# Reordered blocks and openings, deeper expert loads, and a last stage that loads all rows at once and sums six tiles on TensorE

## The chip, the cores and the metric

One core of a Trainium2 chip runs the kernel. The metric is the device time of one execution in microseconds (us); the time before is the median of three runs. All times on a timeline count from the start of the profiled span. The engines are named as the profile names them: PE (TensorE, with PEld its weight loads), DVE (VectorE), ACT (ScalarE), POOL (GpSimd) and SP (SyncE, which here only issues DMAs).

## The reference

One step of a hybrid attention encoder layer, in fp32, over 1072 tokens (16 learned meta tokens, 1024 prompt rows, 32 sample rows with a past of 2048 keys), with model width 1024. Cut to its steps:

```python
xn = rms_norm(h, norm_mix_g)
sb_q, sb_k, sb_v, df_q, df_k, df_v = split(xn @ w_in)        # 6 x 512 columns; df q and k with partial rotary
mix = concat(stick_breaking(sb_q, sb_k, sb_v), diff_attention(df_q, df_k, df_v, lam, subln_g))
h = h + mix @ w_out
xf = rms_norm(h, norm_ffn_g)
group = argmax(xf @ w_group + b_group)                        # 1 of 4
top2 of the group's 8 experts by xf @ w_router + b_router     # gates = group prob * normalised top-2 probs
h = h + sum over the 2 experts of gate * (silu(xf @ w_gate) * (xf @ w_up)) @ w_down    # 32 experts, D_EXPERT 256
y = rms_norm(h, final_norm_g)                                 # meta rows dropped
```

The outputs are y for prompt and sample rows and the new k and v rows of both attention kinds.

## The kernel before

`build` runs seven stages one after the other, each a `Block` of its own in which every engine has its own program: `project` (L185), `attend` (L590), `stacked` (L1034), `mix_out` (L1469), `route` (L1835), `experts` (L2037) and `combine` (L2332). Tokens lie in NT = 9 tiles: eight full ones of 128 rows (FULL = 8) and a last one of 48 (32 sample rows and 16 prompt rows). Where products need fp32 accuracy a matrix is split into a high part `_hi` and a remainder `_lo`, and three products are summed; elsewhere a plain fp32 product is used.

**project.** PE makes 12 blocks of 256 columns. `KINDS` (L193) gives their order, sb q, k, v, then df q, k, v, which is also the order of the columns of w_in (L295). A unit is one block for one tile. ACT copies each product from PSUM to `nat` (or to `vtail`, `vnew` for the last v tile, L347 and L348), DVE applies the rotary to df q and k (`rope`, L449, four operations from L460), PE transposes q and k units (`transpose_qk`, L563, called for the unit before, L584), DVE keeps the transposes (`keep_qT`, L466), and POOL stores the new k and v rows to the outputs (L405 to L414). DVE ends with a chain of six small operations for lambda (L519 to L527).

**stacked** handles the 48-row tile against its past. At its end SP waits for all results (`o_kept`), issues ten stores of the mix rows to `mix_scratch` (L1157, L1158, and eight at L1162) and waits for them. The eight and a part of L1158 hold the 16 prompt rows, which are ready early in the stage.

**mix_out** adds mix @ w_out to h, tile by tile. For tile t, ACT takes the squares of the attention heads (`sub`, L1607), POOL the roots (L1577, L1578), DVE normalises (L1676), PE transposes (L1772), ACT and DVE make the high and low parts (`keep_T`, L1617 and L1685), and PE multiplies (`outputs`, L1776, products at L1789), in two halves of 512 columns. w_out is split in four pieces by ACT (L1615) and DVE (L1682), `split_w(0)` to `split_w(3)`; the left half was loaded earlier, the right half is one load (L1548). The first 512 columns of the mix of tile 0 to 7 are already transposed, in `mixT_sb`; only the last 512 need the transposes.

**route** picks the experts and lists their tokens in tiles of 128; its small exponents pass between DVE and ACT over four semaphores. SP meanwhile loads the first three experts.

**experts.** A loop over at most 48 token tiles (33 here), each of one expert. POOL copies the tile's token indices (L1826) and gathers its rows by an indirect DMA (`gather_tile`, L1829); PE transposes them (L2145); ACT and DVE split the weights (`split_gu` L2221 and L2298, `split_down` L2229 and L2286); PE makes gate and up (L2163, L2172), transposes the hidden rows (L2152) and makes down (L2187); ACT keeps y (L2246) and POOL scatters it to `expert_rows` (L2117). SP's loads of 1 MiB each, gate, up and down, go to rings of four (`w_gu`) and five (`w_dn`) slots; each load waits until the last but one has landed, so two are in flight:

```python
for last_but_one, tiles_in, sem_in, dst, src in ((up_in, t, gate_in, gu5[:, ds(t % GRING, 1), 0], wg),
                                                 (down_in, t, up_in, gu5[:, ds(t % GRING, 1), 1], wu),
                                                 (gate_in, t + 1, down_in, dn4[:, ds(t % DRING, 1)], wd)):
    sp.wait_ge(last_but_one, tiles_in * 16)
```

Before a tile's three loads SP waits for the down product of four tiles earlier (`y_full`, L2100), which frees the slots; load 5, the first of the loop, so needs down(0). POOL's order in the loop is gather t, then scatter t-3, and PE's is gate and up of t, transposes of t+1, down of t-1.

**combine.** For each of nine tiles SP loads the two expert rows per token (`y1`, `y2`, 512 KB each, three buffers each, L2360). DVE adds them to h with the gates (L2415, L2419), ACT sums the squares (L2432), POOL takes the root (L2374, L2377), DVE scales into one of two `o` buffers (`finish`, L2408), and POOL issues the output store (`store`, L2383 to L2388), in the order root(t), store(t-1). DVE's order is the sum of t, then `finish(t-1)`; from tile 2 on it waits for the store that frees its buffer. At its end POOL also waits for all the stores of project (`g["stores"]`).

Of the kernel before, what the change touches and what calls it, by code (L numbers as in the profile page):

```python
# [22 lines left out]
P = 128  # L23
# [161 lines left out]
def project(nc, A, g, st, sb, sem):  # L185
# [7 lines left out]
    KINDS = [("sb", "q"), ("sb", "k"), ("sb", "v"), ("df", "q"), ("df", "k"), ("df", "v")]  # L193
# [83 lines left out]
    def _(sp):  # L277
# [12 lines left out]
        def load_w(b, half):  # L290
# [4 lines left out]
            sp.dma_start(w[w_slot(i)], w_dram[:, chunks(half), BW * b:BW * b + BW]).then_inc(w_in[i % 4], 16)  # L295
# [123 lines left out]
    def _(dve):  # L419
# [77 lines left out]
        for u, (b, t) in enumerate(units):  # L497
# [11 lines left out]
            if u == first_unit[2]:  # L509
# [5 lines left out]
                red.then_inc(lam_sum, 1)  # L515

# [14 lines left out]
    def _(pe):  # L531
# [502 lines left out]
def stacked(nc, A, g, st, sb, sem):  # L1034
# [88 lines left out]
    def _(sp):  # L1123
# [32 lines left out]
        sp.wait_ge(o_kept, NJ)  # L1156
        sp.dma_start(g["mixd"][top:top + NS, 0:512], mix8[0:NS, 0:512]).then_inc(mix_stored, 16)  # L1157
        sp.dma_start(g["mixd"][top:NTOK, 512:D], mix8[:, 512:D]).then_inc(mix_stored, 16)  # L1158
        for p in range(HP):
            for half in range(2):  # L1160
# [3 lines left out]
                    .then_inc(mix_stored, 16)  # L1164
        sp.wait_ge(mix_stored, 160)
# [287 lines left out]
def load_expert(sp, nc, A, g, e):  # L1453
# [15 lines left out]
def mix_out(nc, A, g, st, sb, sem):  # L1469
# [33 lines left out]
    r_full, r_kept = sem(st, "r_full"), sem(st, "r_kept")  # L1503
# [24 lines left out]
    def _(sp):  # L1528
# [7 lines left out]
        def load_x(t):  # L1536
# [11 lines left out]
        sp.dma_start(w[1][:, :, :], A["w_out"][0].rearrange("(c p) n -> p c n", p=P)[:, :, 512:D]) \  # L1548
            .then_inc(g["w_out_in"], 16)
# [52 lines left out]
    def _(act):  # L1602
# [59 lines left out]
    def _(dve):  # L1662
# [802 lines left out]
```

## Time and profile before

| what | us |
|---|---|
| median of 3 runs (1334.17 to 1347.03) | 1338.39 |
| profiled execution | 1336.64 |
| its span on the core | 1334.8 |
| project | 0 to 357 |
| attend | 359 to 626 |
| stacked | 626 to 722 |
| mix_out | 722.7 to 871 |
| route | 871 to 907 |
| experts | 907.5 to 1282 |
| combine | 1282.1 to 1334.8 |

The page gives the busy time of each engine over the span: PE 1126.8 us (84%), DVE 721.1 (54%), ACT 588.4 (44%), POOL 320.1 (24%). A stretch of the span can be asked for by itself; then each engine's busy time and number of instructions in it, the granted TensorE clock (1.00 is 2.4 GHz, 0.50 is 1.2 GHz), the mean busy share of the 16 DMA engines and the GB/s they moved are listed. A row of a timeline has the start, the duration, the engine and line, what is written from what, and in brackets how long the engine was idle before and what released it. A suffix q on an engine (SPq, POOLq) is its queue of instructions that are not counted as work, DMA issues above all. A row of waits has who waited for whom, the sum, how often and the longest.

### The profile page before, as it was taken

How to read it: one execution, taken by the hardware profiler on the slowest of the kernel's cores; microseconds unless marked ns; L12 is line 12 of the kernel's file. 1: busy time of each engine (PE TensorE's matmuls, PEld its weight loads, DVE VectorE, ACT ScalarE, POOL GpSimd, SP SyncE). 2: the span in 40 equal slices, each digit the busy share in tenths (PEclk: the TensorE clock that was granted, in tenths of full speed). 3: DMA queues.
4: the chain of work that ended last, by engine and by line, in shares of the span. 5: the costliest groups of instructions: out<-in, count | busy, mean ns of one | idle time of the engine just before them, and what ended most of it. 6: DMA issues, size and time to landing. Idle time of an engine off the chain costs nothing. (4 is left out here: it accounts for less than half of the span.)

```text
span 1334.8 us, 22637 instructions
## 1 busy us (share of the span) xinstructions
PE 1126.8 (84%) x8231; PEld 910.4 (68%) x8231; DVE 721.1 (54%) x1296; ACT 588.4 (44%) x1090; POOL 320.1 (24%) x438
## 2 busy tenths in 40 slices
PE   5999999999679999997884999837999989888810
PEld 4999999999546666665564788635767767666600
DVE  4432114431156777774552554385778767766636
ACT  4421221121135676764542322105777766666512
POOL 1101210112122334673000211102222222222224
PEclk9999999999879999998987899957999999999955
DMA  5312221121230000002854431076999989988455
GB/s 182 117 35 71 75 87 43 56 73 59 83 132 9 9 10 10 17 10 70 299 157 152 131 113 44 32 289 239 340 334 330 337 315 326 324 317 314 178 198 212
DMA packets 76158, 204.64 MB, mean 153 GB/s; under 512 B 13657, under 2 KB 34393, under 8 KB 67632
## 3 DMA queue, kind: packets, MB, share of 16 engines
q1 hardware_dynamic: 60416, 168.46, 36.2%
q0 software_dynamic: 15664, 35.09, 7.3%
q8 instruction: 55, 0.90, 0.3%
q14 instruction: 23, 0.19, 0.0%
HBM read 183.97 MB, written 37.09 MB: 166 GB/s over the span
## 5 line engine op out<-in xcount | busy, mean ns | idle before, releaser
L559 PE MATMUL psP<-w_hi,xn_hi 128*128 128x256 f32 (+1 forms) x864 | 248.4, 288 | 3.5 <-DVE xn_lo L444 2.0
L559 PE MATMUL psP<-w_lo,xn_hi 128*128 128x256 f32 (+1 forms) x864 | 243.0, 281 | 0.0
L559 PE MATMUL psP<-w_hi,xn_lo 128*128 128x256 f32 (+1 forms) x864 | 242.1, 280 | 0.0
L559 PEld LDWEIGHTS psP<-w_hi,xn_hi 128*128 128x128 f32 (+1 forms) x864 | 156.6, 181 | 4.6 <-DVE xn_lo L444 2.4
L559 PEld LDWEIGHTS psP<-w_lo,xn_hi 128*128 128x128 f32 (+1 forms) x864 | 156.8, 182 | 0.0
L559 PEld LDWEIGHTS psP<-w_hi,xn_lo 128*128 128x128 f32 (+1 forms) x864 | 156.6, 181 | 0.0
L2298 DVE TENSOR_TENSOR gu_lo<-w_gu,gu_hi 128x768 fp32r<-128x768 f32 x132 | 120.2, 952 | 60.3 <-ACT gu_hi L2221 60.3
L2221 ACT ACTIVATE gu_hi<-w_gu 128x768 fp32r (+1 forms) x132 | 104.3, 844 | 96.2 <-DMA w_gu<-in_w_up 56.3
L355 ACT ACTIVATE nat<-psP 128x256 f32<-128x256 f32 (+1 forms) x104 | 40.0, 385 | 233.9 <-PE psP L559 233.9
L2286 DVE TENSOR_TENSOR down_lo<-w_dn,down_hi 128x1024 fp32r<-128x1024 f32 x66 | 77.9, 1222 | 37.8 <-ACT down_hi L2229 36.0
L973 DVE TENSOR_TENSOR_SCAN E<-E,edge 128x257 f32<-128x257 f32 (+7 forms) x32 | 82.0, 2562 | 20.5 <-POOL E L715 20.5
L2172 PE MATMUL psG<-gu_hi,xg_hi 128*128 128x512 f32 x198 | 81.3, 411 | 0.0
L720 POOL TENSOR_TENSOR rZ<-Z,minus_one 128x2 f32<-128x2 f32 x32 | 54.0, 1688 | 109.8 <-ACT Cb L931 109.8
L2172 PE MATMUL psG<-gu_hi,xg_lo 128*128 128x512 f32 x198 | 77.9, 393 | 0.0
L2172 PE MATMUL psG<-gu_lo,xg_hi 128*128 128x512 f32 x198 | 77.3, 390 | 0.0
L2163 PE MATMUL psG<-w_gu,xgT 128*128 (+1 forms) x132 | 65.2, 617 | 12.7 <-DVE hid L2281 9.6
L803 PE MATMUL psZd<-kT_df,qT_df 64*128 64x352 f32 (+9 forms) x224 | 52.4, 548 | 21.2 <-DVE Cb L994 11.4
L2229 ACT ACTIVATE down_hi<-w_dn 128x1024 fp32r (+1 forms) x66 | 66.2, 1060 | 0.0
L1789 PE MATMUL psYm<-wo_hi,mT_hi 128*128 128x512 f32 (+1 forms) x144 | 59.0, 410 | 2.7 <-issue 2.7
L2187 PE MATMUL psYe<-down_hi,hT_hi 128*128 128x512 f32 x132 | 55.1, 417 | 5.5 <-DVE hT_lo L2291 4.9
L1789 PE MATMUL psYm<-wo_lo,mT_hi 128*128 128x512 f32 (+1 forms) x144 | 57.3, 398 | 0.0
L1789 PE MATMUL psYm<-wo_hi,mT_lo 128*128 128x512 f32 (+1 forms) x144 | 57.3, 398 | 0.0
(319 smaller groups left out, 2350.4 us busy)
## 6 DMA issues: line engine op xcount, KB each, us to landing
w_gu<-in_w_gate SPq DMA_DIRECT2D x33, 1024.0 KB
w_gu<-in_w_up SPq DMA_DIRECT2D x33, 1024.0 KB, 7.4
w_dn<-in_w_down SPq DMA_DIRECT2D x33, 1024.0 KB, 7.5
w<-in_w_in SPq DMA_DIRECT2D x18, 512.0 KB, 3.5
y<-expert_rows SPq DMA_DIRECT2D x16, 512.0 KB, 6.4
Kc<-in_cache_sb_k SPq DMA_DIRECT2D x4, 1024.0 KB, 6.5
Vc<-in_cache_sb_v SPq DMA_DIRECT2D x8, 512.0 KB, 7.9
Kc<-in_cache_diff_k SPq DMA_DIRECT2D x4, 1024.0 KB, 9.3
```

The source lines that it names most:

```text
L559: last = nc.tensor.matmul(psP[0:m, u % NPS, 0:BW], x[:, c, tok], y[b % 2][:, c, :], start=first, stop=final)
L720: nc.gpsimd.tensor_tensor(rZ[:, 2 * j:2 * j + 2], Z[:, 2 * j:2 * j + 2], minus[:, :], ALU.pow) \
L803: last = nc.tensor.matmul(psZd[:, h, 0:b - a], g["qT_df"][d, r, m0:m0 + P], g["kT_df"][d, r, a:b], start=True, stop=(b <= m0))
L973: nc.vector.tensor_tensor_scan(u[:, ::-1], u[:, ::-1], edge[:, EDGE - n:EDGE + n + 1], 1.0, ALU.mult, ALU.max).then_inc(scanned, 1)
L1789: last = nc.tensor.matmul(psY[0:m, t % 2, 512 * n:512 * n + 512], x[t % 2][:, c, 0:m], y[n][:, c, :], start=first, stop=final)
L2163: nc.tensor.matmul(out, xgT[:, c, :], gu5[:, ds(slot, 1), :, c, :], start=(c == 0), stop=False)
L2172: last = nc.tensor.matmul(psG[:, :].rearrange("p (g f) -> p g f", g=2), x[:, k, :], w[:, half, :, c, :], start=False, stop=final)
L2187: last = nc.tensor.matmul(psY[:, n, :], x[:, c, :], w[:, c, 512 * n:512 * n + 512], start=first, stop=final)
L2221: nc.scalar.activation(gh[:, half:half + 1, x], gu5[:, ds(slot, 1), x, c:c + HALF, :], ACT.Copy).then_inc(gh_ready, 1)
L2229: nc.scalar.activation(dh[:, c:c + 1, :], dn4[:, ds(slot, 1), c, :], ACT.Copy).then_inc(dh_ready, 1)
L2286: nc.vector.tensor_tensor(dl[:, c:c + 1, :], dn4[:, ds(slot, 1), c, :], dh[:, c:c + 1, :].bitcast(F32), ALU.subtract).then_inc(dl_ready, 1)
L2298: nc.vector.tensor_tensor(gl[:, half:half + 1, x], gu5[:, ds(slot, 1), x, c:c + HALF, :], gh[:, half:half + 1, x].bitcast(F32), ALU.subtra ...
```

## The change

The change has seven parts.

1. **project**: the order of blocks becomes sb q, k, v, df k, df v, df q. A new list `COLUMNS` keeps where each kind's columns lie in w_in. Since the last unit is now a q unit, PE transposes it after the loop and DVE keeps it before the lambda chain.
2. **stacked**: nine of the ten last stores wait only for the second result, and one store, of the 32 sample rows whole, waits for all.
3. **Expert loads** (`load_expert` and `load` in `experts`): each load waits for the previous load of the same kind, so that three are in flight.
4. **mix_out**: the right half of w_out comes in two loads; tile 0's ready half is split first, and PE begins with its products (`outputs(0, 0, 0)`) ahead of the transposes of tile 0; ACT's and DVE's opening orders follow.
5. **route**: four semaphores become two.
6. **experts**: POOL copies the token indices before it waits for the transposes of the last tile, and ACT splits w_down ahead of keeping y.
7. **combine**: 18 y tiles have a buffer each and are loaded without waits, in five groups with a semaphore each; the stores are issued by SP after all loads, from four `o` buffers; tiles 1, 2, 4, 5, 7 and 8 are summed by PE with 128x128 diagonal matrices of the gates (made by ACT from `ident`), in three PSUM buffers, and DVE adds that sum to h in one operation. POOL only takes roots.

The diff, cut to its core:

```diff
@@ -190,7 +190,8 @@
-    KINDS = [("sb", "q"), ("sb", "k"), ("sb", "v"), ("df", "q"), ("df", "k"), ("df", "v")]
+    COLUMNS = [("sb", "q"), ("sb", "k"), ("sb", "v"), ("df", "q"), ("df", "k"), ("df", "v")]
+    KINDS = [("sb", "q"), ("sb", "k"), ("sb", "v"), ("df", "k"), ("df", "v"), ("df", "q")]
@@ -292,7 +293,8 @@
                 sp.wait_ge(w_lo_ready, before[-1] + 1)
-            sp.dma_start(w[w_slot(i)], w_dram[:, chunks(half), BW * b:BW * b + BW]).then_inc(w_in[i % 4], 16)
+            col = 512 * COLUMNS.index(kind_of(b)) + BW * (b % 2)
+            sp.dma_start(w[w_slot(i)], w_dram[:, chunks(half), col:col + BW]).then_inc(w_in[i % 4], 16)
@@ -513,6 +515,7 @@
                 red.then_inc(lam_sum, 1)
+        keep_qT(len(units) - 1)
@@ -582,6 +585,7 @@
                 transpose_qk(u - 1)
+        transpose_qk(len(units) - 1)
@@ -1153,15 +1157,16 @@
         top = FULL * P
-        sp.wait_ge(o_kept, NJ)
-        sp.dma_start(g["mixd"][top:top + NS, 0:512], mix8[0:NS, 0:512]).then_inc(mix_stored, 16)
-        sp.dma_start(g["mixd"][top:NTOK, 512:D], mix8[:, 512:D]).then_inc(mix_stored, 16)
+        sp.wait_ge(o_kept, 2)
+        sp.dma_start(g["mixd"][top + NS:NTOK, 512:D], mix8[NS:LAST, 512:D]).then_inc(mix_stored, 16)
         for p in range(HP):
...
                     .then_inc(mix_stored, 16)
+        sp.wait_ge(o_kept, NJ)
+        sp.dma_start(g["mixd"][top:top + NS, :], mix8[0:NS, :]).then_inc(mix_stored, 16)
         sp.wait_ge(mix_stored, 160)
@@ -1456,12 +1461,13 @@
     if e >= 1:
-        sp.wait_ge(g["up_in"], 16 * e)
+        sp.wait_ge(g["gate_in"], 16 * e)
     sp.dma_start(gu[:, e % GRING, 0], A["w_gate"][0, e].rearrange("(p c) f -> p c f", c=KC)).then_inc(g["gate_in"], 16)
     if e >= 1:
+        sp.wait_ge(g["up_in"], 16 * e)
+    sp.dma_start(gu[:, e % GRING, 1], A["w_up"][0, e].rearrange("(p c) f -> p c f", c=KC)).then_inc(g["up_in"], 16)
+    if e >= 1:
         sp.wait_ge(g["down_in"], 16 * e)
-    sp.dma_start(gu[:, e % GRING, 1], A["w_up"][0, e].rearrange("(p c) f -> p c f", c=KC)).then_inc(g["up_in"], 16)
-    sp.wait_ge(g["gate_in"], 16 * (e + 1))
     sp.dma_start(dn[:, e % DRING], A["w_down"][0, e].rearrange("(c p) n -> p c n", p=P)).then_inc(g["down_in"], 16)
@@ -1545,8 +1552,9 @@
         sp.dma_start(gsub[:, :], A["subln_g"].broadcast_to([P, DFV])).then_inc(gsub_in, 16)
-        sp.dma_start(w[1][:, :, :], A["w_out"][0].rearrange("(c p) n -> p c n", p=P)[:, :, 512:D]) \
-            .then_inc(g["w_out_in"], 16)
+        for c, done in ((slice(0, 4), w_right_in), (slice(4, 8), g["w_out_in"])):
+            sp.dma_start(w[1][:, c, :], A["w_out"][0].rearrange("(c p) n -> p c n", p=P)[:, c, 512:D]) \
+                .then_inc(done, 16)
@@ -1611,8 +1619,14 @@
             n, c = i // 2, slice(4 * (i % 2), 4 * (i % 2) + 4)
-            act.wait_ge(g["w_out_in"], 16 * (n + 1))
+            if i == 2:
+                act.wait_ge(w_right_in, 16)
+            else:
+                act.wait_ge(g["w_out_in"], 16 * (n + 1))
             nc.scalar.activation(wh[n][:, c, :], w[n][:, c, :], ACT.Copy).then_inc(w_hi_ready, 1)
+
+        def keep_sticks(t):
+            return nc.scalar.activation(mh[t % 2][:, 0:4, :], g["mixT_sb"][:, :, P * t:P * t + P], ACT.Copy)
@@ -1620,7 +1634,8 @@
                 t = use[1]
-                nc.scalar.activation(mh[t % 2][:, 0:4, :], g["mixT_sb"][:, :, P * t:P * t + P], ACT.Copy)
+                if t >= 1:
+                    keep_sticks(t)
                 nc.scalar.activation(mh[t % 2][:, 4:8, :], psT[:, 1, :].rearrange("p (c m) -> p c m", c=4),
@@ -1639,13 +1654,14 @@
+        keep_sticks(0).then_inc(first_kept, 1)
         split_w(0)
+        sub(0)
         split_w(1)
-        sub(0)
         keep_T(("m", 0))
         split_w(2)
+        split_w(3)
         sub(1)
-        split_w(3)
@@ -1687,7 +1703,7 @@
                 dve.wait_ge(T_act, u + 1)
-                for n in range(2):
+                for n in range(1 if use[1] == 0 else 0, 2):
                     c = slice(4 * n, 4 * n + 4)
@@ -1730,15 +1746,18 @@
         then(nc.vector.memset(g["logits"][:, :, :], 0.0))
+        dve.wait_ge(first_kept, 1)
+        nc.vector.tensor_tensor(ml[0][:, 0:4, :], g["mixT_sb"][:, :, 0:P], mh[0][:, 0:4, :].bitcast(F32),
+                                ALU.subtract).then_inc(first_kept, 1)
         split_w(0)
-        split_w(1)
         dve.wait_ge(gsub_in, 16)
...
         sub(0)
+        split_w(1)
         keep_T(("m", 0))
         split_w(2)
+        split_w(3)
         sub(1)
-        split_w(3)
@@ -1773,22 +1792,24 @@
-        def outputs(t, n):
+        def outputs(t, n, half=None):
             m = rows_of(t)
             u = use_of[("m", t)]
-            if n == 0:
+            if half == 0:
+                pe.wait_ge(first_kept, 2)
+            elif n == 0:
                 pe.wait_ge(T_act, u + 1)
...
                     pe.wait_ge(h_ready, t - 1)
-            for c in range(KC):
+            for c in range(KC) if half is None else range(4 * half, 4 * half + 4):
                 if t == 0 and c % 4 == 0:
...
                                             y[n][:, c, :], start=first, stop=final)
-            if n == 1:
+            if n == 1 and half != 0:
                 last.then_inc(y_full, 1)
@@ -1805,20 +1826,21 @@
+        outputs(0, 0, 0)
         transpose(("m", 0))
-        for t in range(NT + 1):
-            if 0 < t < NT - 1:
+        outputs(0, 0, 1)
+        outputs(0, 1, 0)
+        transpose(("m", 1))
+        outputs(0, 1, 1)
+        for t in range(1, NT + 1):
+            if t < NT - 1:
                 transpose(("m", t + 1))
...
                 outputs(t, 0)
-            if t == 0:
-                transpose(("m", 1))
-            if t >= 1:
-                transpose(("x", t - 1))
+            transpose(("x", t - 1))
             if t < NT:
                 outputs(t, 1)
-            if t >= 1:
-                router(t - 1)
+            router(t - 1)
...
             e = sp.value_load(g["tile_expert"][0:1, ds(t, 1)], min_val=0, max_val=NE - 1)
-            for last_but_one, tiles_in, sem_in, dst, src in ((up_in, t, gate_in, gu5[:, ds(t % GRING, 1), 0], wg),
-                                                             (down_in, t, up_in, gu5[:, ds(t % GRING, 1), 1], wu),
-                                                             (gate_in, t + 1, down_in, dn4[:, ds(t % DRING, 1)], wd)):
-                sp.wait_ge(last_but_one, tiles_in * 16)
-                sp.dma_start(dst, src[ds(e, 1)].rearrange("o p c f -> p o c f")).then_inc(sem_in, 16)
+            for done, dst, src in ((gate_in, gu5[:, ds(t % GRING, 1), 0], wg), (up_in, gu5[:, ds(t % GRING, 1), 1], wu),
+                                   (down_in, dn4[:, ds(t % DRING, 1)], wd)):
+                sp.wait_ge(done, t * 16)
+                sp.dma_start(dst, src[ds(e, 1)].rearrange("o p c f -> p o c f")).then_inc(done, 16)
@@ -2104,8 +2125,13 @@
             pool.wait_ge(x_in, t * 16)
+            nc.gpsimd.tensor_copy(g["token_idx"][:, :], g["slot_token"][:, ds(t, 1)]).then_inc(g["idx_copied"], 1)
+            pool.wait_ge(g["idx_copied"], t + 1)
             pool.wait_ge(xT_full, t)
-            gather_tile(pool, nc, g, t)
+            pool.sem_inc(turn, 1)
+            pool.indirect_dma_start(out=xg[:, :], out_offset=None, in_=g["xn2d"],
+                                    in_offset=bass.IndirectOffsetOnAxis(ap=g["token_idx"][:, 0:1], axis=0),
+                                    bounds_check=NTOK - 1, oob_is_err=False).then_inc(x_in, 16)
@@ -2261,8 +2287,8 @@
             split_gu(t, t % GRING, 1)
+            split_down(t - 1, (t - 1) % DRING)
             keep_y(t - 2)
-            split_down(t - 1, (t - 1) % DRING)
             keep_hT(t - 1)
@@ -2331,69 +2357,79 @@
+    NO = 4
+    y1 = [sb(st, f"y1_{t}", [P, D]) for t in range(NT)]
+    y2 = [sb(st, f"y2_{t}", [P, D]) for t in range(NT)]
...
+    o = [sb(st, f"o{i}", [P, D]) for i in range(NO)]
...
+    on_pe = [t for t in range(NT) if t % 3]
+    NPC = 3
+    diag = sb(st, "diag", [P, len(on_pe), 2, P])
+    psC = st.enter_context(nc.psum_tensor("psC", [P, NPC, 1024], F32))
...
+    def added_by(t):
+
+        return sum(1 if s in on_pe else 2 for s in range(t + 1))
+
+    def group_of(t):
+        return [t in tiles for tiles in load_groups].index(True)
+
+    def stores_before(t):
+
+        return sum(2 if s == FULL else 1 for s in range(t % NO, t, NO))
+
     @blk.sync
     def _(sp):
...
+        for n, tiles in enumerate(load_groups):
+            for t in tiles:
+                m = rows_of(t)
+                for j, dst in enumerate((y1, y2)):
+                    sp.dma_start(dst[t][0:m, :], g["ysd"][NTOK * j + P * t:NTOK * j + P * t + m, :]) \
+                        .then_inc(y_in[n], 16)
+            if n == 0:
                 sp.dma_start(gfin[:, :], A["final_norm_g"].rearrange("(o d) -> o d", o=1).broadcast_to([P, D])) \
                     .then_inc(g_in, 16)
+        for t in range(NT):
+            sp.wait_ge(o_ready, t + 1)
+            r, done = o[t % NO], o_stored[t % NO]
+            if t == 0:
+                sp.dma_start(y_rows[0:P - META, :], r[META:P, :]).then_inc(done, 16)
+            elif t < FULL:
+                sp.dma_start(y_rows[P * t - META:P * t + P - META, :], r[:, :]).then_inc(done, 16)
+            else:
+                sp.dma_start(ys_rows, r[0:NS, :]).then_inc(done, 16)
+                sp.dma_start(y_rows[SEQ - TAIL:SEQ, :], r[NS:LAST, :]).then_inc(done, 16)
+        for i in range(NO):
+            sp.wait_ge(o_stored[i], 16 * sum(2 if t == FULL else 1 for t in range(i, NT, NO)))
@@ -2402,35 +2438,58 @@
                 dve.wait_ge(g_in, 16)
...
+            dve.wait_ge(rs_steps, 2 * t + 3)
+            if t >= NO:
+                dve.wait_ge(o_stored[t % NO], 16 * stores_before(t))
+            nc.vector.scalar_tensor_tensor(o[t % NO][0:m, :], g["h"][0:m, t, :], rs[0:m, t:t + 1], gfin[0:m, :],
                                            ALU.mult, ALU.mult).then_inc(o_ready, 1)
...
             ht = g["h"][0:m, t, :]
...
+            if t in on_pe:
+                k = on_pe.index(t)
+                dve.wait_ge(pe_summed, k + 1)
+                nc.vector.tensor_tensor(ht, psC[0:m, k % NPC, :], ht, ALU.add).then_inc(added, 1)
+            else:
+                n = group_of(t)
+                dve.wait_ge(y_in[n], 32 * len(load_groups[n]))
+                nc.vector.scalar_tensor_tensor(ht, y1[t][0:m, :], g["gates"][0:m, t, 0:1], ht, ALU.mult, ALU.add) \
+                    .then_inc(added, 1)
+                dve.wait_ge(added, added_by(t) - 1)
+                nc.vector.scalar_tensor_tensor(ht, y2[t][0:m, :], g["gates"][0:m, t, 1:2], ht, ALU.mult, ALU.add) \
+                    .then_inc(added, 1)
             if t >= 1:
...
     def _(act):
+        for k, t in enumerate(on_pe):
+            for x in range(2):
+                last = nc.scalar.activation(diag[:, k, x, :], g["ident"], ACT.Copy, scale=g["gates"][:, t, x:x + 1])
+            last.then_inc(diag_ready, 1)
         for t in range(NT):
...
+
+    @blk.tensor
+    def _(pe):
+        for k, t in enumerate(on_pe):
+            m, n = rows_of(t), group_of(t)
+            pe.wait_ge(diag_ready, k + 1)
+            pe.wait_ge(y_in[n], 32 * len(load_groups[n]))
+            if k >= NPC:
+                pe.wait_ge(added, added_by(on_pe[k - NPC]))
+            for c in range(0, D, 512):
+                for x, y in enumerate((y1, y2)):
+                    last = nc.tensor.matmul(psC[0:m, k % NPC, c:c + 512], diag[0:m, k, x, 0:m], y[t][0:m, c:c + 512],
+                                            start=(x == 0), stop=(x == 1))
+            last.then_inc(pe_summed, 1)
```

## Rows read from the trace of the kernel before

**Rows 1.** Stretches: us, busy PE PEld DVE ACT POOL, clock, DMA share, GB/s.

```profile
1282.00:1335.00 53.00, 0.00 (x0) 0.00 (x0) 33.77 (x27) 10.34 (x18) 23.04 (x29) 0.50 0.70 258
950.00:1250.00 300.00, 275.61 (x1230) 204.26 (x1229) 220.29 (x281) 209.28 (x307) 83.00 (x111) 1.00 0.92 328
```

**Rows 2.** Timeline, 349 to 360: start us, us, engine, line, op, idle before.

```profile
350.98 0.37 ACT L348 ACTIVATE vnew_df<-psP 32x256 f32<-32x256 f32 x1
...
352.14 0.50 POOL L406 DMA_DIRECT2D out_diff_v_prompt<-vtail_df  x1
...
359.50 0.51 POOL L726 MEMSET dv<- 1x512 f32 x1 [6.86 <-POOLq L148]
```

**Rows 3.** Timeline of DVE, 299 to 309: a rope operation, a lambda operation.

```profile
299.52 0.22 DVE L460 TENSOR_TENSOR rot<-nat,const 48x64 f32<-48x64 f32 x1 [1.98 <-ACT nat L355]
...
307.94 0.15 DVE L519 TENSOR_TENSOR lam<-lam 128x1 f32<-128x1 f32 x1
```

**Rows 4.** Timeline, 716 to 723, the end of the stacked stage.

```profile
716.19 0.55 ACT L1357 ACTIVATE mix<-psO 32x128 f32<-32x128 f32 x2 [1.94 <-PE psO L1255]
...
717.60 3.68 SPq L1162 DMA_DIRECT2D mix_scratch<-tmix  x8
722.70 0.35 SPq L1534 DMA_DIRECT2D mixt<-mix_scratch  x1
```

**Rows 5.** Timeline of PE, 735 to 736, the first output product.

```profile
735.50 0.76 PE L1789 MATMUL psYm<-wo_hi,mT_hi 128*128 128x512 f32 x1 [2.70 <-issue]
```

**Rows 6.** Timeline of SP, loads of expert weights.

```profile
880.28 0.35 SPq L1460 DMA_DIRECT2D w_gu<-in_w_gate  x1
882.79 0.34 SPq L1463 DMA_DIRECT2D w_gu<-in_w_up  x1
...
932.49 0.38 SPq L2093 DMA_DIRECT2D w_gu<-in_w_gate  x1
...
1238.78 0.34 SPq L2093 DMA_DIRECT2D w_gu<-in_w_gate  x1
```

**Rows 7.** Waits of SP, 905 to 1282: us in all, times, longest us.

```profile
SPq L2093 <- DMA w_dn<-in_w_down: 87.5, 27, 4.7
SPq L2093 <- DMA w_gu<-in_w_gate: 76.4, 28, 6.4
SPq L2093 <- DMA w_gu<-in_w_up: 65.5, 27, 5.1
...
SPq L2088 <- PE psYe L2187: 6.4, 2, 6.1
```

**Rows 8.** DMA issues, 950 to 1250: count, KB each, median us to landing.

```profile
w_dn<-in_w_down SPq DMA_DIRECT2D x27, 1024.0 KB, 7.6
...
xg<-normed_scratch,token_idx POOLq DMA_INDIRECT x28, 7.2
```

**Rows 9.** DMA issues, 871 to 907: the first gather, with no load in flight.

```profile
xg<-normed_scratch,token_idx POOLq DMA_INDIRECT x1, 4.0
```

**Rows 10.** Waits of all engines, 907 to 1282.

```profile
POOL xg L1829 <- POOL token_idx L1826: 26.7, 31, 0.9
```

**Rows 11.** Groups by line, 1281 to 1335: busy us, mean ns, idle before, releasers.

```profile
L2408 DVE SCALAR_TENSOR_TENSOR o<-h,rs,gfin 128x1024 f32<-128x1024 f32 (+1 forms) x9 | 11.5, 1282 | 7.8 <-DMA out_y_prompt<-o 6.4 <-POOL rs L2377 1.4
L2415 DVE SCALAR_TENSOR_TENSOR h<-y,gates,h 128x1024 f32<-128x1024 f32 (+1 forms) x9 | 11.5, 1279 | 21.0 <-DMA y<-expert_rows 21.0
L2377 POOL TENSOR_TENSOR rs<-ss,nh 128x1 f32<-128x1 f32 (+1 forms) x9 | 10.9, 1216 | 0.8
```

**Rows 12.** Timeline of PE, two groups of fp32 products, 512 columns each.

```profile
910.70 3.78 PE L2163 MATMUL psG<-w_gu,xgT 128*128 128x512 f32 x4 [1.18 <-ACT xg_hi L2212]
...
1242.72 1.98 PE L2163 MATMUL psG<-w_gu,xgT 128*128 x4 [1.32 <-DVE hid L2281]
```

**Rows 13.** DMA issues, 1281 to 1335.

```profile
out_y_sample<-o POOLq DMA_DIRECT2D x1, 128.0 KB, 2.2
```

**Rows 14.** Timeline of POOL, 1330 to 1335, the kernel's last issue.

```profile
1331.05 0.49 POOL L2388 DMA_DIRECT2D out_y_prompt<-o  x1
```

More of the change, by code:

```diff
@@ L1878, in route @@
     psMap = st.enter_context(nc.psum_tensor("psMap", [P, 512], F32))
-    g_sub, g_exp, d_sub, d_exp = (sem(st, n) for n in ("g_sub", "g_exp", "d_sub", "d_exp"))
+    subtracted, exponents = sem(st, "r_subtracted"), sem(st, "r_exponents")
     pairs_ready, counts_full, one_hot_ready, map_parts = (sem(st, n) for n in ("pairs", "counts", "one_hot", "map_parts"))
@@ L2018, in _ @@
     def _(act):
-        act.wait_ge(g_sub, 1)
-        nc.scalar.activation(ge[:, :, :], ge[:, :, :], ACT.Exp).then_inc(g_exp, 1)
-        act.wait_ge(d_sub, 1)
-        nc.scalar.activation(dd[:, :], dd[:, :], ACT.Exp).then_inc(d_exp, 1)
+        act.wait_ge(subtracted, 1)
+        nc.scalar.activation(ge[:, :, :], ge[:, :, :], ACT.Exp).then_inc(exponents, 1)
+        act.wait_ge(subtracted, 2)
+        nc.scalar.activation(dd[:, :], dd[:, :], ACT.Exp).then_inc(exponents, 1)
     @blk.tensor
@@ L2343, in combine @@
     g_in = sem(st, "gfin_in")
-    y1_in = [sem(st, f"y1_in{i}") for i in range(B)]
-    y2_in = [sem(st, f"y2_in{i}") for i in range(B)]
-    added, summed, squared, rs_ready, o_ready = (sem(st, n) for n in ("c_add", "c_sum", "c_sq", "c_rs", "c_o"))
-    ms_ready, nh_ready = sem(st, "c_ms"), sem(st, "c_nh")
-    o_stored = [sem(st, f"o_stored{i}") for i in range(2)]
+    load_groups = [[0], [1], [2, 3], [4, 5], [6, 7, 8]]
+    y_in = [sem(st, f"y_in{n}") for n in range(len(load_groups))]
+    added, squared, rs_steps = (sem(st, n) for n in ("c_add", "c_sq", "c_rs"))
+    diag_ready, pe_summed, o_ready = sem(st, "c_diag"), sem(st, "c_pe_summed"), sem(st, "c_o")
+    o_stored = [sem(st, f"o_stored{i}") for i in range(NO)]
     blk = st.enter_context(nc.Block())
@@ L2351, in combine @@
     ys_rows = A["y_sample"].rearrange("a s d -> (a s) d")
+    def added_by(t):
[4 more added lines that the diff above has]
+        return sum(2 if s == FULL else 1 for s in range(t % NO, t, NO))
     @blk.sync
     def _(sp):
-        for t in range(NT):
-            m = rows_of(t)
-            if t >= B:
-                sp.wait_ge(summed, t - B + 1)
-            for j, (dst, done) in enumerate(((y1, y1_in), (y2, y2_in))):
-                sp.dma_start(dst[t % B][0:m, :], g["ysd"][NTOK * j + P * t:NTOK * j + P * t + m, :]) \
-                    .then_inc(done[t % B], 16)
-            if t == 0:
+        for n, tiles in enumerate(load_groups):
[5 more added lines that the diff above has]
+            if n == 0:
                 sp.dma_start(gfin[:, :], A["final_norm_g"].rearrange("(o d) -> o d", o=1).broadcast_to([P, D])) \
                     .then_inc(g_in, 16)
+        for t in range(NT):
[10 more added lines that the diff above has]
+            sp.wait_ge(o_stored[i], 16 * sum(2 if t == FULL else 1 for t in range(i, NT, NO)))
     @blk.gpsimd
     def _(pool):
-        nc.gpsimd.memset(nh[:, :], -0.5).then_inc(nh_ready, 1)
-        pool.wait_ge(nh_ready, 1)
+        nc.gpsimd.memset(nh[:, :], -0.5).then_inc(rs_steps, 1)
+        pool.wait_ge(rs_steps, 1)
         def root(t):
@@ L2413, in _ @@
             ht = g["h"][0:m, t, :]
-            dve.wait_ge(y1_in[t % B], 16 * (t // B + 1))
-            nc.vector.scalar_tensor_tensor(ht, y1[t % B][0:m, :], g["gates"][0:m, t, 0:1], ht, ALU.mult, ALU.add) \
-                .then_inc(added, 1)
-            dve.wait_ge(added, t + 1)
-            dve.wait_ge(y2_in[t % B], 16 * (t // B + 1))
-            nc.vector.scalar_tensor_tensor(ht, y2[t % B][0:m, :], g["gates"][0:m, t, 1:2], ht, ALU.mult, ALU.add) \
-                .then_inc(summed, 1)
+            if t in on_pe:
[10 more added lines that the diff above has]
+                    .then_inc(added, 1)
             if t >= 1:
@@ L2426, in _ @@
     def _(act):
+        for k, t in enumerate(on_pe):
+            for x in range(2):
+                last = nc.scalar.activation(diag[:, k, x, :], g["ident"], ACT.Copy, scale=g["gates"][:, t, x:x + 1])
+            last.then_inc(diag_ready, 1)
         for t in range(NT):
             m = rows_of(t)
-            act.wait_ge(summed, t + 1)
+            act.wait_ge(added, added_by(t))
             if t >= 1:
```

40 lines of the change are left out of this document (9 added, 31 removed).

## The prediction

> **What bounds the kernel now.** I read the busy times by stage first, then the timeline at each border of two stages, the waits of the expert stage, and for the last stage the groups by line and the chain that ended last. The program is a row of seven blocks, and no instruction of one begins before the one ahead has ended on every engine. So each block has its own limit, and its opening and closing lie bare. I price the edits block by block, on the profiled execution of 1336.64 us (span 1334.8), which stands 1.75 us below the median 1338.39 of the three runs.
>
> The two large blocks that the edits touch are bound by different things. In the expert stage the DMA engines were busy 92% of the stretch from 950 to 1250, with PE busy 275.61 of 300 us [rows 1]. Which of the two sets the pace is read from SP: it waited 87.5, 76.4 and 65.5 us for its own weight loads and 6.4 us for PE to free a slot [rows 7]. So a load is issued late because an earlier load is late. Gate loads go from 932.49 (tile 5) to 1238.78 (tile 32): 306.3 us over 27 tiles, 11.34 us for 3 MiB [rows 6]. The last stage, 53 us, has no PE work, DVE busy 33.77 us and the DMA engines at 70% [rows 1]; DVE stood idle 21.0 us for y rows and 6.4 us for output stores [rows 11].
>
> **Projection's end.** Now the last columns are df v: ACT ends its last copy at 351.35, POOL issues stores to 352.64, and the next block starts at 359.50 [rows 2], 6.86 us after POOL's last issue. With df q last, nothing is left to store; the tail is instead serial: last product copied by about 350.97, four rope operations at 0.15 to 0.2 us apart (0.8), two transposes (0.4), eight small copies (0.9) and the six lambda operations (1.2), by the durations of [rows 3] with their handoffs. That ends at 354.2. How long the border then takes is bounded by the two in the rows: 1.42 us from SP's last issue ending at 721.28 to the start at 722.70 [rows 4], and the 6.86 us here. I take the first, since what differs is a store in flight from POOL's queue: start at 355.6, **-3.9 us**; the other end is 361.1, +1.6.
>
> **End of the stacked stage.** After ACT's last copy (716.74) SP issues ten stores one by one until 721.28, the next block starting at 722.70 [rows 4]. Nine move ahead of the wait, onto data ready long before, and go out behind SP's last cache load; one of 128 KB stays: issue 0.35, landing 2.2 as the 128 KB store of [rows 13], border 0.2, so 719.3 and **-3.4 us** (at least -1.5 if the moved ones still drain then, at most -4.2 by the 1.42 us border).
>
> **Opening of the output projection.** PE's first product ran at 735.50 [rows 5], behind sums, root and transposes of tile 0. The sticks half needs none of these, only a split of w_out and of mixT, so PE begins about 8 us earlier with a quarter of tile 0's products. But the next thing wanted is tile 1's and 2's normalised rows, whose chain over ACT, POOL and DVE is only reordered. **-1 us**, bounds 0 to -2.5.
>
> **Route.** Merged semaphores release the same instructions: 0.
>
> **Experts, loads.** A load now waits for the previous load of its own kind, so three are in flight instead of two. From one side: with loads alone, two in flight, 1 MiB was issued every 2.51 us (882.79 against 880.28 [rows 6]), while among gathers and scatters it took 11.34/3 = 3.78. Two were thus enough to feed the engines there; what the third can fill is the 8% that they idled [rows 1]: 11.34 x 0.92 = 10.43, so 0.9 us a tile, 24 us over 27 tiles. [...] I take a seventh of the idle share, 0.12 us a tile, **-3 us**, nearer the lower end because 92% is a mean over engines and the last of sixteen sets each landing.
>
> **Experts, gather.** The index copy moves ahead of the wait for PE's transposes, which takes 0.18 us and the 0.86 us handoff (26.7 us over 31 [rows 10]) off each gather's way, about 1.2 us with its wake. In mid-stage the loads set the pace and it is hidden. It shows twice: at the start, where tile 2's gather delays the down product that frees load 5, and at the end, where the last gather comes before the last two tiles. **-2.5 us**, 0 to -3. Nothing is queued behind the new order on POOL that was not behind the old. The swap of ACT's w_down split and its y copy: 0 to -1, no other engine waits long for either; 0.
>
> **Combine, loads.** All 18 y tiles (some 8.8 MiB with the final gain) are queued at once. At the 2.5 us per MiB of [rows 6] they take 22 us after 2 us of start, so the last lands near 1307 on the old clock of this stage, which begins at 1282.06. First tile near 1286.
>
> **Combine, sums.** Six tiles go to PE. DVE's lines show 1.28 us an operation [rows 11], and it has 27 of them; 21 are left, 26.9 against 34.6 us. PE does four fp32 products of 512 columns per tile; two took 1.98 us at the high clock and 3.78 at the low one [rows 12], so 4.0 or 7.6 us a tile, 24 or 45 for six. The clock stood at 0.50 in this stage [rows 1], its lower level of 1.2 GHz, and the 3.78 us row, PE's second group after a long idle stretch, shows that it begins there. I take one and a half tiles low and the rest high, since loads and not diagonals are what it waits for until 1307: tile 8 is summed at about 1316. Twelve diagonals on ACT at some 0.3 us each lie under the first loads.
>
> **Combine, stores.** They move from POOL's queue to SP's, behind every load. In [rows 6] each load is released by a landing, and two in flight land 2.51 us apart, one after another; so I let the first store land after the last load, near 1308.5. DVE has four output buffers, so finish(4) waits until then. Behind it stand ten operations of 1.28 us, to 1321.3, with ACT's square (1.25) and POOL's root (1.2 [rows 11] and less for the scale) partly exposed before the last: 1322.6. Two issues and the 2.2 us landing [rows 13] give 1325.5, and the border at the end is short, as POOL no longer issues last: it issued until 1331.54 [rows 14] for a span of 1334.8. End at 1325.9: **-9 us**. If stores ran beside the loads, DVE would not stop and PE's tile 8 would decide, at 1322: -13. If the landing of the loads stretches as in the old stage (6.4 us waits for stores), 0.
>
> The Trainium skill, page "DMA: Bandwidth & Descriptors", section "Queues, rings and completion order", says that SP owns one row of rings and that on each DMA engine descriptors are consumed in ring order. That speaks against this edit, since a store on POOL's queue would not stand behind the loads. No run here has stores on SP's queue behind loads; by the rule the sum is the -9 above, without it -13.
>
> **Sum.** -3.9 - 3.4 - 1 - 3 - 2.5 - 9 = -22.8, so 1313.8 on the profiled run, and 1315.6 from the median: I say 1315.
>
> **Rivals.**
> (a) The third load fills the engines: 10.6 us a tile, -20 instead of -3, about 1298. For it: SP waits 229 us in all for loads [rows 7]. Against: 92% is near full.
> (b) PE stays at the low clock in combine, pausing for each load group: six tiles at 7.6 us from 1290.5 end at 1336, then add, square, root, finish, store, 8 us: 1344 instead of 1334.8, +9 instead of -9: 1334, no change. Against: with loads done by 1307 PE has no more pauses.
> (c) The edits of the expert stage give nothing and the borders half: -9 - 1 - 3.6 = -13.6, 1325.
> (d) The slower one: the gather becomes the chain. Alone it landed in 4.0 us [rows 9], beside two loads in 7.2 [rows 8]. With three it lands at 7.2 x 3/2 = 10.8 if all share alike; issue to issue is landing plus 1.4 us of transposes and handoff, 12.2 us against 11.34. That is +0.86 over 28 tiles, +24, and with -17.3 from the other blocks 1345. It decides from a landing of 9.9 us on. Against: by the step from 4.0 to 7.2, 1.6 a load, it would land at 8.8 and stay hidden.
> (e) That an edit doesn't do what it says: the start at 359.50 is late for something else than POOL's stores; then only +5.5 on the forecast, 1320.
>
> **Chances.** Forecast with (e) 0.52, (a) 0.18, (b) 0.12, (c) 0.11, (d) 0.07. A measurement of this kernel tells about 1%, so faster is below 1325: all of the forecast but a little, (a), and near half of (c), 0.74; within 1% 0.21; slower 0.05 from the far end of (d). The range: forecast's own 1304 to 1326, drawn out to (a)'s 1296 and (b)'s 1336.
>
> **What would show it.** Right: the second block starts near 355.6 with POOL idle before it; one store after ACT's last copy in stacked; loads 11.2 us a tile with three in flight and landing near 11; a gather of 8 to 9 us that still ends before PE asks; in the last stage a DVE wait for an output store near 24 us from its start, PE's clock rising by its second tile. Wrong: gate loads further apart than 11.34 us, PE waiting for xg in every tile, or PE at 0.50 to the end with DVE waiting for psC.

## The result and the profile after

The changed kernel takes 1299.47 us (median of four runs, 1293.29 to 1301.87) against 1338.22: a ratio of 0.9681, 95% interval 0.9641 to 0.9721. That is 38.8 us less, where 23.4 were forecast. The profiled execution took 1301.30 us (span 1299.5), 35.3 less than the one before. From the first instructions of each stage on the timelines of both:

| stage | before, us | after, us | difference | forecast |
|---|---|---|---|---|
| project, to the start of attend | 359.5 | 356.05 | -3.45 | -3.9 |
| attend | 266.8 | 266.7 | 0 | 0 |
| stacked | 96.4 | 95.5 | -1.0 | -3.4 |
| mix_out | 148.4 | 146.8 | -1.6 | -1 |
| route | 36.4 | 36.5 | +0.1 | 0 |
| experts | 374.6 | 352.5 | -22.1 | -5.5 |
| combine, to the end of the span | 52.7 | 45.5 | -7.2 | -9 |

The other 3.4 us between the medians are scatter: the profiled execution of before lies 1.6 us below its median, that of after 1.8 above. The first and the last stage came out near the forecast, and the expert stage gave four times as much. Stretches of the profile after, with the columns of [rows 1]:

```profile
1254.00:1299.50 45.50, 24.12 (x48) 9.25 (x48) 25.50 (x21) 13.96 (x30) 11.43 (x19) 0.73 0.80 300
930.00:1200.00 270.00, 265.11 (x1193) 199.00 (x1193) 217.30 (x271) 208.64 (x298) 79.06 (x108) 1.00 0.98 367
```

In mid-stage, while expert loads are in flight, PE is now busy 265 of 270 us: it is the bound. The DMA engines' share rose from 0.92 to 0.98, and they carry 367 GB/s where they carried 328. The waits of SP in the expert stage say the same of PE; they answer to [rows 7]:

```profile
SPq L2114 <- DMA w_dn<-in_w_down: 91.3, 27, 4.2
SPq L2110 <- PE psYe L2213: 87.9, 28, 11.3
...
SPq L2114 <- DMA w_gu<-in_w_up: 31.0, 23, 2.1
```

SP waits 87.9 us for PE to free a slot, where it waited 6.4. Gate loads run from 927.00 (tile 5) to 1196.18 (tile 32), 9.97 us a tile against 11.34 [rows 6]:

```profile
927.00 0.37 SPq L2114 DMA_DIRECT2D w_gu<-in_w_gate  x1
...
1196.18 0.35 SPq L2114 DMA_DIRECT2D w_gu<-in_w_gate  x1
```

Yet each transfer takes longer, from issue to landing [rows 8]:

```profile
w_dn<-in_w_down SPq DMA_DIRECT2D x27, 1024.0 KB, 9.8
...
xg<-normed_scratch,token_idx POOLq DMA_INDIRECT x30, 7.7
```

The first border, from the timeline after (answers to [rows 2]): DVE's lambda chain ends at 355.55 and the next stage begins half a microsecond later.

```profile
355.33 0.22 DVE L530 SCALAR_TENSOR_TENSOR lam<-lam,const 128x1 f32<-128x1 f32 x1
...
356.06 0.51 POOL L730 MEMSET dv<- 1x512 f32 x1 [57.28 <-POOLq L148]
```

The end of stacked (answers to [rows 4]): eight stores go out from 707.67 to 712.77, one is left after ACT's copy, and the border from that copy's end took 2.3 us (715.90 to 718.23) against 6.0.

```profile
707.67 5.10 SPq L1165 DMA_DIRECT2D mix_scratch<-tmix  x8
715.92 0.30 SPq L1169 DMA_DIRECT2D mix_scratch<-mix  x1
718.23 0.35 SPq L1541 DMA_DIRECT2D mixt<-mix_scratch  x1
```

The last stage after, groups by line and three rows of its timeline ([rows 11, 12] before):

```profile
L2444 DVE SCALAR_TENSOR_TENSOR o<-h,rs,gfin 128x1024 f32<-128x1024 f32 (+1 forms) x9 | 11.5, 1275 | 1.8 <-POOL rs L2429 1.8
...
L2453 DVE TENSOR_TENSOR h<-psC,h 128x1024 f32<-128x1024 f32 (+1 forms) x6 | 7.3, 1217 | 9.9 <-PE psC L2490 9.9
```

```profile
1264.32 9.78 PE L2490 MATMUL psC<-y,diag 128*128 128x512 f32 x16 [20.59 <-DMA y<-expert_rows]
1270.70 1.22 DVE L2453 TENSOR_TENSOR h<-psC,h 128x1024 f32<-128x1024 f32 x1 [8.89 <-PE psC L2490]
...
1274.30 7.11 PE L2490 MATMUL psC<-y,diag 128*128 128x512 f32 x16 [0.21 <-DMA y<-expert_rows]
```

No DVE operation waits for an output store any more. What it waits for is PE's sum of tile 1: 8.9 us. Some 2.5 us of these passed before PE had the rows (it began at 1264.32), and then PE's first two tiles took 9.78 us, the start of it at the low clock (granted 0.50 from 1264.3 to 1267.0, 1.00 from 1270.6 on), against 7.11 for the next two.

### The profile page after: what moved, and what is told of

The parts are those of the page before. It is cut to its first block and busy times, and to the rows that moved or that the text cites. A ratio compares the mean times of both kernels' runs of the same rounds, so it can differ in the third digit from the quotient of the medians.

```text
span 1299.5 us, 22678 instructions
## 1 busy us (share of the span) xinstructions
PE 1150.7 (89%) x8279; PEld 922.3 (71%) x8279; DVE 718.3 (55%) x1290; ACT 597.6 (46%) x1102; POOL 304.7 (23%) x428
## 5 line engine op out<-in xcount | busy, mean ns | idle before, releaser
L2247 ACT ACTIVATE gu_hi<-w_gu 128x768 fp32r (+1 forms) x132 | 104.4, 845 | 38.8 <-PEq L178 28.7
L438 DVE TENSOR_TENSOR w_lo<-w,w_hi 128x1024 fp32r<-128x1024 f32 x18 | 22.1, 1226 | 97.2 <-ACT w_hi L331 97.2
```

Source lines behind the costliest of these rows:

```text
L2247: nc.scalar.activation(gh[:, half:half + 1, x], gu5[:, ds(slot, 1), x, c:c + HALF, :], ACT.Copy).then_inc(gh_ready, 1)
```

## The experiments

Profiles differ by some us in stages that no edit touched, so each edit is read from the length of its own stage. Even there a stage that no edit touched spreads: the expert stage of the changed kernel over 351.1 to 354.8 us, that of before over 371.4 to 374.6, the changed last stage over 44.3 to 45.8. These are the lengths in one profile of each:

| kernel | stacked | mix_out | experts | combine | ratio to before, interval |
|---|---|---|---|---|---|
| before | 96.4 | 148.4 | 374.6 | 52.7 | |
| after | 95.5 | 146.8 | 352.5 | 45.5 | 0.9681, 0.9641 to 0.9721 |
| a1_two_in_flight | 88.4 | 147.1 | 373.1 | 45.2 | 0.9834, 0.9751 to 0.9918 |
| a2_late_copy | 94.9 | 147.2 | 352.1 | 45.6 | 0.9682, 0.9607 to 0.9757 |
| a3_y_first | 88.4 | 147.0 | 362.5 | 45.5 | 0.9736, 0.9658 to 0.9814 |
| b1_three_in_flight | 105.5 | 147.5 | 365.3 | 52.3 | 0.9888, 0.9811 to 0.9965 |
| c1_old_combine | 95.5 | 146.9 | 354.1 | 52.3 | 0.9762, 0.9720 to 0.9804 |
| c2_sums_on_dve | 92.7 | 146.6 | 351.1 | 48.4 | 0.9703, 0.9668 to 0.9738 |
| c3_stores_on_pool | 92.7 | 146.8 | 354.8 | 47.5 | 0.9702, 0.9663 to 0.9742 |
| p1_last_stores_by_sp | 95.5 | 147.1 | 371.4 | 53.2 | single run |
| f1_filler | 90.1 | 146.8 | 353.8 | 44.3 | 0.9682, 0.9627 to 0.9736 |
| d1_tile1_on_dve | 88.6 | 147.1 | 354.0 | 44.0 | 0.9656, 0.9602 to 0.9710 |
| m1_old_opening | 96.5 | 148.5 | 353.3 | 45.8 | 0.9722, 0.9650 to 0.9795 |
| g1_tile1_and_filler | 87.6 | 146.9 | 353.6 | 43.1 | 0.9653, 0.9616 to 0.9690 |

### Where the expert stage's 22 us came from

**a1_two_in_flight** puts the old order of waits back into the changed kernel:

```diff
-                sp.wait_ge(done, t * 16)
+                sp.wait_ge(last_but_one, tiles_in * 16)
```

> The changed kernel with the old order of waits for expert loads (two in flight). Theory D (the depth of the load queue gave the expert stage's 22 us): the stage goes back from 352.5 us to 370 or more, SP waits again for loads and hardly for PE's down product (under 15 us against 87.9), gate loads 11.2 us apart or more, total 1316 to 1320. Rival G (the earlier index copy and ACT's order gave most of it): the stage stays under 360 us and the total under 1308.

Measured: the stage takes 373.1 us, gate loads 11.26 us apart (919.97 to 1224.01 over 27 tiles), and SP's waits are those of before:

```profile
SPq L2114 <- DMA w_dn<-in_w_down: 89.5, 27, 4.7
SPq L2114 <- DMA w_gu<-in_w_gate: 88.3, 28, 5.0
SPq L2114 <- DMA w_gu<-in_w_up: 51.3, 26, 3.9
...
SPq L2109 <- PE psYe L2213: 9.4, 3, 6.2
```

Depth is necessary: without it the other two edits of the stage give 1.5 us, which is within the spread (p1, with the old stage, reads 371.4). **b1_three_in_flight** asks whether it is enough, by giving the kernel before three loads in flight and nothing else (the same line the other way round).

> The kernel before with three loads in flight and nothing else changed. Theory D: the expert stage goes from 374.5 us to about 355, total 1318 to 1322. Rival G: the stage stays above 368 us, total above 1331.

It is not: 365.3 us, -9.3 of the 22 (-6.1 against p1's old stage), between the two expectations; gate loads come 10.32 us apart (943.58 to 1222.13 over 27 tiles). The DMA engines, with the columns of [rows 1]:

```profile
950.00:1230.00 280.00, 268.52 (x1191) 198.18 (x1190) 209.53 (x270) 201.34 (x299) 76.31 (x109) 1.00 0.96 355
```

**a2_late_copy** and **a3_y_first** undo the other two edits of the stage, one at a time; the cut shown is a3's:

```diff
-            split_down(t - 1, (t - 1) % DRING)
             keep_y(t - 2)
+            split_down(t - 1, (t - 1) % DRING)
```

> The changed kernel with the index copy back behind the wait for PE's transposes. Theory D: the loads no longer set the pace, PE does (98% busy), so a gather issued 1.2 us later is hidden in mid-stage and costs 1 to 3 us at the stage's two ends, total 1300 to 1303. Rival G: the gather is what paces PE now, each tile costs about 1 us more, total 1315 or more.

> The changed kernel with ACT keeping y before it splits w_down, as before. Theory D: 0 to 3 us, total 1299 to 1303. Rival (the swap is what let PE run at 98%): ACT waits for scatters ahead of the split, PE waits for w_down's parts, total 1308 or more.

The index copy is worth nothing beyond the spread (352.1 against 352.5 us), so depth and ACT's order alone, which a2 has, make up the 22. The order of two ACT operations is worth 10 us (362.5, gate loads 10.27 apart): the size and the mechanism of the rival, though the total, 1306.87 us, fell between the two expectations. Waits of a3 in mid-stage (937 to 1223), and below of the changed kernel (944 to 1220), show how:

```profile
ACT y L2272 <- DMA expert_rows<-y,idx: 75.7, 27, 3.6
DVE down_lo L2312 <- ACT down_hi L2255: 67.8, 28, 3.1
...
PEld psYe L2213 <- DVE down_lo L2312: 13.4, 17, 1.2
```

```profile
ACT y L2272 <- DMA expert_rows<-y,idx: 25.4, 24, 1.4
...
DVE down_lo L2312 <- ACT down_hi L2255: 10.7, 28, 0.4
```

ACT may not overwrite y until the scatter of the tile before has landed. With y first, the w_down split stands in ACT's queue behind that wait, DVE's half behind the split, and PE's down product behind both. In b1, which has the old order too, the same two waits are 77.0 and 72.5 us (950 to 1240), so the scatter is what three loads alone run into. So there are three limits one behind the other, and each edit only takes the front one away: the load queue (11.3 us a tile), the scatter through ACT (10.3), PE (9.97).

### The last stage

**c1_old_combine** puts the old last stage whole into the changed kernel; **c2_sums_on_dve** keeps the new loads and stores but sums all tiles on DVE (`on_pe = []`); **c3_stores_on_pool** keeps the new loads and sums but has POOL issue the stores after its roots.

> The changed kernel with the old last stage whole. The last stage goes from 45.5 us back to about 52.7; by the prediction's step (9 us) it would be 54. The other stages stay.

> The changed kernel's last stage with its loads, groups and stores, but all nine sums on DVE (27 operations of 1.28 us, no PE). Theory L (loading at once gave the gain, since DVE's old waits were for loads and stores): 45 to 47 us for the stage, PE's part worth 2 us at most. Rival T (the sums on TensorE gave it): 50 us or more. A third outcome, under 44 us, would say that PE's low clock at the start costs more than its help gives.

> The changed kernel's last stage with the output stores on POOL's queue, after each root, four buffers as now. If stores on SP's queue behind the loads are a cost (the first one landed 9.5 us after its issue), the first store lands under 5 us here; since no DVE operation waited for a store buffer, the stage gains nothing from that, and pays for POOL's issues among its roots and at the kernel's end: 45 to 50 us. If the order on the queue mattered, under 44 us.

The stage takes 52.3, 48.4 and 47.5 us, against 45.5. So the whole is worth 6.8; of it the sums on PE are worth 2.9 and the stores by SP 2.0, the rest (about 2, if they add) coming with the loads. With a spread of 1.5 us in the unchanged stage, these shares hold to about 1 us each. In c3 the first store landed 7.2 us after its issue instead of 9.5, and nothing needed it sooner. c2 came out between its two theories.

**d1_tile1_on_dve** takes tile 1 from PE and gives tiles 2 and 3 load groups of their own:

```diff
-    on_pe = [t for t in range(NT) if t % 3]
+    on_pe = [2, 4, 5, 7, 8]
-    load_groups = [[0], [1], [2, 3], [4, 5], [6, 7, 8]]
+    load_groups = [[0], [1], [2], [3], [4, 5], [6, 7, 8]]
```

> The changed kernel with tile 1 summed by DVE (five tiles on PE) and tiles 2 and 3 in load groups of their own; the final gain is counted with the first group. In the changed kernel DVE stood 8.9 us for PE's sum of tile 1, made at the low clock, and was the bound from then on. The last stage should go from 45.5 to 42 to 43 us. Rival: the loads, which land in one stream, set the time, and the stage stays at 45.

44.0 us, 1.5 less where 2.5 to 3.5 were expected; and f1 below, whose last stage is unchanged, reads 44.3, so this profile alone does not show a gain. DVE's wait for PE fell from 8.9 to 4.5 us, now for tile 2, again PE's first. But DVE's first sum began 7.5 us after the stage's start instead of 5.2, since it now waits for the final gain as well, and `finish(4)` waited 0.15 us for the first output store, which landed 14.6 us after its issue.

### Borders, opening and the clock

**p1_last_stores_by_sp** leaves the old block order and has SP issue the two stores that POOL issued last.

> The kernel before with the last two stores of the projection issued by SP, which waits for them, in place of POOL. If POOL's late issue is what makes the border 6.9 us long, the second stage starts near 355 instead of 359.5 (351.6, two issues of 0.5, landing 2, border 0.3), with the block order unchanged. If it is something else, it starts near 359.5.

The next stage began at 360.96, later and not earlier (this profile runs 2.7 us behind from the first stage on: ACT's last copy ends at 354.08 against 351.35). The instructions that the trace lists for the end of the block, before, in p1, and after, show why:

```profile
L148 POOLq DRAIN  x1: 6872/6872/6872, 352.4 to 352.4; - x1
```

```profile
L148 POOLq DRAIN  x1: 6438/6438/6438, 354.3 to 354.3; - x1
```

```profile
L148 POOLq DRAIN  x1: 6883/6883/6883, 298.5 to 298.5; - x1
```

POOL ends this block with an instruction of 6.4 to 6.9 us. In p1 its program still ran to the last unit, and the instruction came as late as before, without the two stores; from ACT's last copy to the next stage it is 6.9 us there, against 8.2, so the two stores account for 1.3 at most. With df q last, POOL's program ends 54 us earlier (298.5 against 352.4), and the same 6.9 us lie under PE's products.

**m1_old_opening** puts the old output-projection stage back.

> The changed kernel with the old output-projection stage whole. The prediction's 1 us: the stage goes from 146.8 us (146.6 to 147.2 in seven profiles) to about 148. If the opening is worth nothing, it stays at 147; profiles of the old stage read 147.1 to 148.4.

148.5 us against 146.8. In m1 PE's first product came 12.8 us after the block's start (734.05, the block starting at 721.25), as before [rows 5]; in the changed kernel it came after 4.9 (723.17, from 718.23). Of those 7.9 us about 1 reaches the stage's end: the old stage reads 147.1 to 148.5 us in four profiles, the new one 146.6 to 147.2 in ten, so m1's 1.7 is the far side of it.

**f1_filler** and **g1_tile1_and_filler** look at the scatter of runs. In the stacked stage the granted clock fell to 0.50 in most profiles. The changed kernel, then g1, in stretches of 10 us:

```profile
682.80:692.80 10.00, 7.63 (x100) 3.84 (x99) 3.74 (x13) 5.88 (x13) 0.00 (x0) 0.83 0.65 206
692.80:702.80 10.00, 10.00 (x61) 8.58 (x60) 1.30 (x5) 2.12 (x2) 0.00 (x0) 0.50 0.22 63
```

```profile
685.10:695.10 10.00, 9.60 (x126) 6.20 (x117) 4.28 (x15) 6.20 (x14) 0.00 (x0) 1.00 0.64 198
695.10:705.10 10.00, 10.00 (x125) 8.81 (x124) 2.19 (x8) 2.57 (x5) 0.00 (x0) 1.00 0.64 202
```

f1 adds 16 products that nothing reads to PE's wait of 2.4 us ahead of the fall; g1 has nine of them and d1's edit. f1's cut:

```diff
+                    if j == NJ - 1 and n == 3:
+                        pe.wait_ge(o_kept, 3)
+                        for x in range(16):
+                            nc.tensor.matmul(psO[:, 0, 256:384], g["ident"], g["ident"], start=True, stop=True)
```

> The changed kernel with 16 needless 128x128 products put on PE in the stacked stage, in the 2.4 us in which PE waits for a free score buffer (fourth chunk of the last job's scores; their result goes to columns of PSUM that nothing reads). In profiles so far this stage took 88.4 us where the granted clock stayed at its upper level to the end and 92.7 to 105.5 us where it fell to 0.50 for some 10 to 20 us right after that wait. If the wait's idle time brings the fall, the stage takes 88 to 90 us here and runs scatter less, total near 1293. If the fall has another cause, the stage still takes 92 us or more in the profile or the total stays at 1299.

> Both edits together on the changed kernel: tile 1 of the last stage on DVE, and nine needless products (2.2 us, inside the 2.4 us wait) in the stacked stage. The last stage 44 us; the stacked stage 88.4 to 88.8 us if the clock does not fall after the wait, 92 or more if it does; the total 1290 to 1293 and a scatter of runs under 5 us if the fall is avoided every time, 1295 with a scatter of 5 us or more if it isn't.

With the products the clock stayed at 1.00 after the wait in both profiles (f1 spent 3.84 us on them, 1.5 more than the wait held). But it also stayed there in three profiles without them (a1, a3, d1), so two profiles don't show that they prevent the fall, and f1's total is not below the changed kernel's by more than its interval. g1's median is 1295.18 us (1292.48 to 1297.03), the lowest of all; its interval overlaps that of the changed kernel, and with a scatter of 4.6 us it fits neither of its two outcomes whole. Its last stage, with d1's edit, took 43.1 us; with d1's 44.0 that makes two profiles below the 44.3 to 45.8 of the unchanged stage, a gain of 1 to 2 us that two profiles suggest and do not settle.

## Why the prediction was too small

**Experts, loads (-3 forecast).** This is the step that failed. I worked out that a third load could fill the 8% that the DMA engines idled, which is 10.43 us a tile, and then counted a seventh of it. No run here shows anything that holds the third load to a seventh. What b1 shows, with the third load as its only edit, is as much as the whole: 10.32 us a tile, the share up from 0.92 to 0.96 and the rate from 328 to 355 GB/s; in the changed kernel they are 0.98 and 367. The share alone was not the full measure of what the engines could carry: it rose by 4% in b1 and by 7% in the changed kernel, the rate by 8% and 12%. What in the engines makes the difference was not tried. The Trainium skill, page "Perfetto Trace Analysis", section "Identifying the Most-Contended Engine", says that for DMA occupancy misleads, because there are sixteen engines, and that HBM utilization should be used instead. The traces here agree, in that the rate rose more than the share.

Rival (a) had the loads' pace nearly right (10.6 us a tile, 10.3 in b1), but not what it is worth: the last gate load came 60.9 us before the stage's end in b1 (1222.13 to 1283.00) against 43.3 before, so that of the 28 us that the loads gained 9.3 were left. That its total of 1298 is close to the 1299.47 measured is luck: 10 us of it came from ACT's swap, which it did not count.

**Experts, ACT's swap (0 forecast).** This term failed too. I cost it at nothing because no engine waited long for either operation in the trace before. That was true at 11.34 us a tile and said nothing of what would be late at 10.3. In the trace before ACT already waited for the scatter (18.4 us over 13 tiles, in all waits of the stage), and the swap was the edit that took the next limit away. The third load and the swap together gave 22 us; the third load alone 9.3, and the swap without it (a1, with the index copy) at most 1.5.

**Experts, gather (-2.5 forecast).** Worth 0 within the spread (a2): neither the opening of the stage nor its last tiles were paced by the gather, as I had read them to be.

**Combine (-9 forecast, -7.2).** The size was near, one step of the mechanism wrong. The first store did land late, 9.5 us after its issue and 28.6 us into the stage, where the working had 26.4. But finish(4) did not wait for it: it began 30.1 us into the stage, after DVE had stood 8.9 us for PE's first sum. In d1, with that wait halved, finish(4) began at 29.2 and did wait, by 0.15 us, so the store was nearly the bound. Its late landing agrees with the rule of ring order in the Trainium skill ("DMA: Bandwidth & Descriptors", section "Queues, rings and completion order"). But from POOL's queue, in c3, the first store also landed only 27.5 us into the stage, so the order on the queue is not shown to be what delays it. PE's last sum ended 34.8 us after the stage's start, where the working had 34.

**Borders and opening.** The projection's end gave 3.45 for 3.9, but by two errors that nearly cancel, which is luck: the serial tail ended at 355.55 where the working had 354.2, and the border then took 0.5 us where it had 1.42. The reason given was wrong as well: not stores in flight (before, the DMA engines moved nothing from 353.5 to 359.4), but POOL's closing instruction, which now runs 54 us earlier. In this rival (e) was right about the cause, though not about what it would cost. The end of stacked gave 3.6 us from ACT's last copy to the next stage, for 3.4 (the terms of that working add up to 719.5 and not 719.3, so to 3.2); the stage shows only 1.0 of it, since in this profile the lower clock lasted longer in its middle (715.35 is 92.6 us after its start, 716.19 was 89.9). The opening gave about 1, as forecast (1.6 in this pair of profiles).

No slower rival came near: the gather landed in 7.7 us, far from the 9.9 from which it would have decided.

## What to carry to other kernels

Several edits to one pipeline are not priced one by one against today's waits: write down the limits in the order in which they would be met (here loads at 11.3 us a tile, scatter through ACT at 10.3, PE at 9.97), and ask of each edit which of them it moves. For transfers, read the GB/s beside the busy share, over a stretch in which transfers are in flight throughout, and discount the idle part only with a row that shows what holds it. And when an engine's waits for a transfer are short today, look at what is queued behind that wait on the same engine before calling a change of order free.

## What was not expected of the hardware

POOL's closing instruction of a block took 6.4 to 6.9 us in project and 5.45 us in experts, where it is bare in every profile, since POOL issues the last scatter; at the end of route it took 4.4 to 4.7 us, at the ends of attend, of the output projection and of combine under 1 us, in combine before with ten stores issued by POOL. What sets its length was not tried. The granted clock in the stacked stage, with the same instructions, stayed at its upper level to the end in some profiles and fell to 0.50 for 10 us and more in others; the stage took 88 to 90 us in the first and 93 to 105 in the second. How much of the scatter between runs of one kernel comes from this is not shown, since each kernel has one profile.
